# A streaming encoder on eight cores: the first two weight loads without their wait for x

**Trace summary.** One profiled execution on the slowest core, in us unless ns is written; L12 is line 12 of the kernel. 1 busy time (PEld: TensorE's weight loads), 2 busy tenths in 40 slices (PEclk: granted clock), 3 DMA queues, 4 the chain that ended last, 5 costly groups with the idle time before them and its releaser, 6 DMA issues.

```text
span 3139.7 us, 69889 instructions; the slowest of 8 cores (3130.2 to 3139.7 us)
## 1 busy us (share of the span) xinstructions
PE 3020.3 (96%) x24501; PEld 2319.0 (74%) x24576; DVE 2029.3 (65%) x3386; ACT 1683.4 (54%) x2547; POOL 496.2 (16%) x908
## 2 busy tenths in 40 slices
PE   6599999999999999999898999999999999999999
PEld 3377877778777777877676777787777777777777
DVE  5666676666857667675565666667666685766653
ACT  5465563645646356472563735647364574635532
POOL 1011212112121111211111111121111212111111
PEclk9799999999999999999999999999999999999999
DMA  9486978869697796968869779696886968779696
GB/s 177 74 132 113 153 115 136 136 115 169 103 145 120 129 165 101 153 104 169 142 106 181 112 123 147 97 153 104 133 139 100 159 102 142 119 120 152 108 169 119
DMA packets 164784, 411.04 MB, mean 131 GB/s; under 512 B 48352, under 2 KB 56672, under 8 KB 164448
## 3 DMA queue, kind: packets, MB, share of 16 engines
q0 software_dynamic: 142464, 378.59, 76.8%
q1 hardware_dynamic: 21984, 27.97, 3.1%
HBM read 771.88 MB, written 14.20 MB: 250 GB/s over the span
## 4 chain that ended last, share of the span: by engine, by line
PE 84%; DVE 8%; issue 4%; ACT 2%; DMA 2%; DVEq 0%; ACTq 0%; SPq 0%
PE ps L506 56%; PE ps L657 22%; DVE yb L875 2%; PE ps L512 2%; DVE gs L1076 2%; PE ps L537 1%; DMA x<-xT 1%; PE ps L595 1%; DMA yT<-x 1%; PE ps L610 1%; DVE act L872 1%; ACT pT L796 1%; PE ps L558 1%; DVE a_f L872 1%; DVE gs L872 0%
## 5 line engine op out<-in xcount | busy, mean ns | idle before, releaser
L506 PE MATMUL ps<-xf,w 128*128 128x288 bf16 x11264 | 1449.1, 287 | 20.5 <-DVE gs L1076 8.2
L506 PEld LDWEIGHTS ps<-xf,w 128*128 128x128 bf16 x11264 | 1092.6, 98 | 360.7 <-issue 82.2
L506 PE MATMUL ps<-xa,w 128*128 128x288 bf16 x5376 | 699.0, 288 | 12.7 <-DVE xa L875 9.7
L657 PE MATMUL ps<-act,w 128*128 128x288 bf16 x5632 | 709.6, 286 | 1.2 <-DVE act L872 1.1
L657 PEld LDWEIGHTS ps<-act,w 128*128 128x128 bf16 x5632 | 549.7, 98 | 142.7 <-issue 4.6
L506 PEld LDWEIGHTS ps<-xa,w 128*128 128x128 bf16 x5376 | 528.3, 98 | 153.6 <-issue 17.5
L1120 POOL DMA_DIRECT2D w<-WA x536 | 285.7, 535 | 1620.9 <-PE ps L506 1228.9
L1076 DVE TENSOR_SCALAR gs<-ps 128x576 f32<-128x576 f32 x352 | 266.1, 756 | 210.8 <-PE ps L506 196.1
L826 ACT ACTIVATE sg<-gs 128x576 f32<-128x576 f32 x352 | 238.7, 678 | 289.9 <-DVE gs L1076 287.4
L869 DVE TENSOR_TENSOR x<-ps,x 128x288 f32<-128x288 f32 (+1 forms) x384 | 205.1, 553 | 269.8 <-PE ps L506 144.2
L872 DVE TENSOR_TENSOR gs<-ps,gs 128x576 f32<-128x576 f32 x352 | 265.9, 755 | 140.5 <-ACT sg L826 95.8
(11 more groups left out here) (117 smaller groups left out, 1961.8 us busy)
## 6 DMA issues: line engine op xcount, KB each, us to landing
w<-WA POOLq DMA_DIRECT2D x536, 512.0 KB, 9.7
w<-WD POOLq DMA_DIRECT2D x256, 352.0 KB, 5.6
x<-xT SPq DMA_DIRECT2D x16, 576.0 KB, 12.5
yT<-x SPq DMA_DIRECT2D x16, 576.0 KB, 9.7
a_f<-memT SPq DMA_DIRECT2D x16, 256.0 KB, 9.8
mkcTs<-mkcT POOLq DMA_DIRECT2D x16, 128.0 KB, 10.4
vall<-mvc POOLq DMA_DIRECT2D x64, 32.0 KB, 8.6
o_mv<-kf SPq DMA_DIRECT2D x8, 128.0 KB, 14.5
```

The costliest lines, as they stand in the source:

```text
L506: ins = e.matmul(u[:, 512 * si:512 * si + H], w[:, k, co:co + 128], src[:, k, H * si:H * si + H], start=n == 0, stop=n == len(ks) - 1)
L657: ins = e.matmul(u_dn[:, 512 * si:512 * si + H], w[:, k, :], act[:, 11 * hf + k, H * si:H * si + H], start=hf == 0 and k == 0, stop=hf == ...
```

**Starting point.**

| | before |
|---|---|
| time, median of 3 runs | 3178.81 us (3141.43 to 3266.07) |
| time of the profiled execution | 3141.58 us |
| its span | 3139.7 us (cores: 3130.2 to 3139.7) |
| TensorE busy | 3020.3 us, 96% |
| VectorE, ScalarE, GpSimd busy | 65%, 54%, 16% |
| chain that ended last | TensorE 84%, VectorE 8%, issue 4%, ScalarE 2%, DMA 2% |
| weight tiles to landing, median | 9.7 us (512 KB), 5.6 us (352 KB) |
| queue of the weights | 378.59 MB, 76.8% of the 16 DMA engines' time |

**Reference program.**

```python
def layer(x, mem_k, mem_v, cache_k, cache_v, conv_state, ...):
    u = rms_norm(x, attn_norm_g) @ w_in            # (B, L, 1792)
    q, k, v, cb, cc, cx, mq = jnp.split(u, SPLIT_IDX, axis=-1)
    a = window_attention(q, k, v, sinks)           # q and k normalised by head
    cy = cb * causal_conv(cc * cx, conv_state, conv_w)
    mo = memory_attention(mq, mem_k, mem_v)
    h = x + concat(rms_norm(a), rms_norm(cy), rms_norm(mo)) @ w_out
    gate, up = jnp.split(rms_norm(h, ffn_norm_g) @ w_gate_up, 2, axis=-1)
    return h + (jax.nn.silu(gate) * up) @ w_down

for l in range(4):
    yp = layer(yp, *memory_kv(mem_prompt, ...), None, None, None, *lw[l])
    ys = layer(ys, cache_mem_k[l], ..., *lw[l])
```

**Change tried.** The first two weight loads each waited for one tile of x of the first group, the third and the fourth; GpSimd's issues are in order, so all later ones waited behind them. Both waits are gone. Nothing else is changed.

```diff
         def gpsimd_program(e):
             for n, key in enumerate(TILES):
                 kind, l, i, t = key
-                if n == 0:
-                    e.wait_ge(ld_x[0][2], 16)
-                elif n == 1:
-                    e.wait_ge(ld_x[0][3], 16)
-                elif n >= NW:
+                if n >= NW:
                     e.wait_ge(*done(*TILE_END[TILES[n - NW]]))
                 if kind == "A":
                     e.dma_start(out=wb[n % NW][:], in_=WA[l, i]).then_inc(ld_w[n % NW], 16)
```

**Outcome.** Run time stayed within half a per cent, up by 0.25%.

The change made the kernel slower by a quarter of a per cent. The ratio of the times after to before is 1.0025, 95% interval [1.0016, 1.0035]; on a base of 3140 us that is 7.9 us, between 5.0 and 11.0. The medians of 16 runs each are 3147.78 us after and 3141.14 us before. The first measurement of before, 3178.81 us, was the middle of only three scattered runs (3141.43 to 3266.07 us); in some runs the cores of one die are granted a lower TensorE clock and the time is longer, and the ratio leaves such runs out.

What follows compares the result with a forecast made beforehand. It took TensorE to bound the whole kernel and the norm of x its first 30 us. Up to 7.7 us of contention less 1.6 us slack gave +6 us (0 to +20); it expected 3156 us, from 3138 to 3205 us.

Steps and rivals of the forecast that it cites:

- What bounds the start: First 30 us: the norm of x sets the pace; VectorE's xa releases the first product at 22.92 us.
- earlier weights bring nothing: First products: weights issued from 13.15 us already come in time, so an earlier load removes no wait from the path.
- The size of the contention: DMA engines while x lands: weights take half their time, making the first product an estimated 6 us later.
- 1.6 us of slack: Fourth tile of x: there by 14.96 us, needed at 16.59 us, so 1.6 us of its delay costs nothing.
- the term for the sharing: Four tiles of x, 7.7 us at 308 GB/s: with half the engines' time gone, up to 7.7 us more.
- the delay is never given back: After the first product: TensorE is 96% busy, so the estimated 6 us delay stays to the end.
- The strongest other side: Early DMA backlog, 24 to 28 us: worked off sooner, first step ends some 5 us faster, near 3136 us.
- the sum: Whole kernel: +6 us, 0.2%, between 0 and +20 us.
- the number: Whole kernel: the expected time of 3156 us, from 3138 to 3205 us.
- Within 2%: Whole kernel: the time changes by no more than 2% either way, chance 0.97.

**Why the prediction was right in its mechanism and missed in its number.**

**The main cause.** The kernel became slower because the weights' transfers, let loose at 1.55 us, took 64% of the DMA engines' time (8 to 24 us) while x of the first group landed. The last of its four squares then started at 23.97 us and not at 16.59 us, and the first product at 30.31 us and not at 22.92 us. With only the first four weight loads let loose the kernel lost the same quarter of a per cent (ratio 1.0025 [1.0014, 1.0037]); with all weights held back until x was there, which is hardly more than the kernel before did, it lost nothing (0.9997 [0.9988, 1.0006]).

**What bounds the start, and that earlier weights bring nothing: right.** The prediction said that the norm of x sets the pace and that the weights already came in time. On all eight cores the first product is released by VectorE's scaled x, before and after, and up to 140 us no product waited for a transfer in either kernel. On the slowest core the first weight tile landed at 22.0 us before, 0.9 us ahead of the first product; letting the weights go at 1.55 us only widened this margin.

**The size of the contention: right in kind, undersized.** It took half of the engines' time for the weights and up to 7.7 us more for x, less 1.6 us of slack, so 6 us. Measured was 7.4 us between the two slowest cores, 7.7 us between the medians of eight. The slack was read rightly: the fourth tile of x was there by 14.96 us before and at 23.97 us after, 9.0 us later, and less the 1.6 us that is the 7.4 us. It is the slack of the fourth tile; the second had none, and with the first weight load alone let loose that one came 3 us late and the first product 3.0 us late. Too small was the term for the sharing, 7.7 us for 9.0 us, and it came that near because two errors in it partly cancelled. The queue of x got 36% of the time and not 50%, since the queues moved equal numbers of packets (486 and 488 in 16 us) and a packet of the weights' queue took 0.346 us against 0.195 us; at 36% all four tiles would have taken 13.6 us more (7.7 / 0.36 less 7.7, an estimate). But the first tile was not held up: its square started at 7.43 us, before at 7.25 us (medians of eight cores). For the other three an estimate by 36% of 308 GB/s gives 16 us, and from the first square to the fourth it was 16.79 us on the slowest core, before 8.49 us.

**That the delay is never given back: right.** 7.7 us at the first product became 7.2 us at the first SwiGLU and 7.6 us at the last group's first store. With x delayed by the memory tokens instead, the first product came 2.9 us later and the ratio was 1.0009 [1.0000, 1.0019], 2.8 us between 0 and 6.0.

**The strongest other side, a backlog worked off sooner and 5 us won: it did not come.** At most 0.5 us of the delay was made up before the first SwiGLU (7.7 against 7.2 us).

**The step that failed is the last, from the sum to the number.** The sum said +6 us, a slowdown. The number given was 3156 us, against a table that showed 3178.81 us before: read against that median it says 23 us faster, while the measured change is slower. Read against the profiled execution, 3141.58 us, it says 14 us slower, more than twice the sum. The prediction took 3141.58 and 3178.81 us for one broad spread and put the number between them. The runs showed no single broad spread: of the 16 runs of before, ten lie from 3137.19 to 3141.43 us and the other six from 3178.81 us upwards, and of the 16 after, eleven lie from 3146.65 to 3149.34 us. The profiled execution was the right base, and 3141.58 + 6 = 3147.6 us, where the median after is 3147.78 us. That this is so close is partly luck, as the profiled execution lies at the upper end of the ten and the 6 us were 1.4 to 1.7 us too few. "Within 2%" held (1.0025), and the change that was measured is the small slowdown of the sum, not the speedup of the number.

**What to carry to other kernels.**

A load that is not needed yet should wait until the loads that the first work hangs on have landed, even when its buffer and the issuing engine are idle, as long as it still lands before its own first use (here by 0.9 us on the slowest core). The test is in the trace: if the first user of a tile is released by something else, an earlier transfer of it has nothing to give and can take from whoever is being waited for. A change worth a few microseconds is read from the start times of the same instruction before and after on all cores, and the forecast stands on the execution whose profile was read, not on the middle of three scattered times.

**What the runs showed of the hardware.**

Two busy queues shared the DMA engines by packets and not by time: 488 to 486 with eight weight loads let loose, 461 to 458 with four, at 65.9 and 64.8% of the time against 37.1 and 37.2%. Nor was it by bytes: from 20 to 24 us 150 and 147 packets were 0.48 and 0.38 MB. This held from 8 us on; from 6 to 8 us it was 58 to 36. The sharing itself cost no bytes. 220 GB/s landed from 8 to 24 us, and in the kernel before, where x landed first at 308 GB/s (8 to 12 us) and the weights behind it at 163 GB/s (24 to 28 us), 222 GB/s in the same stretch. The weights are read as f32 and land as bf16, so 163 GB/s landed are 326 GB/s read, about the 308 GB/s of x. That a packet of the weights is slow because twice its bytes are read is argued from these rates and was not tried by itself.

Weight loads issued at 1.55 us did not hold up the first tile of x: its square started at 7.43 us, before at 7.25 us (medians of eight cores), while the second came 3.7 us later (13.88 against 10.23 us).

One load let loose cost 3.0 us at the first product, the next three together 4.4 us (7.4 less 3.0), and the last four 0.3 us more (7.7 less 7.4).
